# Routing taken into the output projection tile by tile; the norm's row products on VectorE, the scatters alone on GpSimd

**Profile.** The page is one execution under the profiler, slowest core; times in us unless marked ns, Lnnn a source line. Parts: engine busy times, 40 slices in busy tenths (PEclk is TensorE's granted clock), DMA queues, the critical chain, the costliest instruction groups (busy, mean ns, idle before and its releaser), DMA issues. The chain is left out here.

```text
span 2782.0 us, 35412 instructions
## 1 busy us (share of the span) xinstructions
PE 2311.3 (83%) x13331; PEld 2013.5 (72%) x13331; DVE 1810.8 (65%) x1721; ACT 1358.0 (49%) x1283; POOL 337.9 (12%) x224
## 2 busy tenths in 40 slices
PE   6989888678679786578844999999999999999962
PEld 6989778668667675578733787777777778777750
DVE  2217455458663343536445888889889888888848
ACT  2115454263252352123213676777777777777731
POOL 0000102016000000000222011101111111111104
PEclk8889998889877897789956999999999999999985
DMA  3213225661416434174125899999999999999953
GB/s 110 68 45 101 69 73 157 205 186 51 137 45 201 133 111 145 65 235 127 69 108 197 328 372 360 373 368 369 370 375 369 380 360 368 369 369 367 368 217 128
DMA packets 292410, 615.25 MB, mean 221 GB/s; under 512 B 25924, under 2 KB 186096, under 8 KB 258716
## 3 DMA queue, kind: packets, MB, share of 16 engines
q1 hardware_dynamic: 258988, 554.68, 55.4%
q0 software_dynamic: 12112, 34.30, 3.2%
q10 hardware_dynamic: 21216, 24.95, 2.6%
HBM read 549.86 MB, written 66.64 MB: 222 GB/s over the span
## 5 line engine op out<-in xcount | busy, mean ns | idle before, releaser
L2535 DVE TENSOR_TENSOR ew_lo<-ew_raw,ew_hi 128x2048 fp32r<-128x2048 f32 x384 | 874.8, 2288 | 146.0 <-ACT ew_hi L2584 144.9
L2584 ACT CAST ew_hi<-ew_raw 128x2048 fp32r<-128x2048 f32 x384 | 732.9, 1916 | 292.2 <-PE bank L2487 224.5
L363 PE MATMUL bank<-x_hi,p_hi 128*128 128x256 f32 (+1 forms) x1184 | 369.0, 312 | 85.2 <-DVE p_lo L341 61.8
L363 PE MATMUL bank<-x_lo,p_hi 128*128 128x256 f32 (+1 forms) x1184 | 355.8, 300 | 0.0
L363 PE MATMUL bank<-x_hi,p_lo 128*128 128x256 f32 (+1 forms) x1184 | 354.2, 299 | 0.0
L363 PEld LDWEIGHTS bank<-x_hi,p_hi 128*128 128x128 f32 x1184 | 246.9, 209 | 107.4 <-issue 74.6
L2487 PE MATMUL bank<-ew_hi,ex_hi 128*128 128x512 f32 x1024 | 279.5, 395 | 0.4 <-DVE ex_lo L2540 0.4
L2487 PE MATMUL bank<-ew_hi,ex_lo 128*128 128x512 f32 x1024 | 275.5, 391 | 0.0
L2487 PE MATMUL bank<-ew_lo,ex_hi 128*128 128x512 f32 x1024 | 275.0, 391 | 0.0
L363 PEld LDWEIGHTS bank<-x_lo,p_hi 128*128 128x128 f32 x1184 | 246.7, 208 | 1.6 <-issue 1.6
L363 PEld LDWEIGHTS bank<-x_hi,p_lo 128*128 128x128 f32 x1184 | 245.1, 207 | 0.0
(11 more groups left out here) (485 smaller groups left out, 3913.2 us busy)
## 6 DMA issues: line engine op xcount, KB each, us to landing
ew_raw<-in_moe_w SPq DMA_DIRECT2D x384, 1024.0 KB, 7.0
p_raw<-in_w_in SPq DMA_DIRECT2D x74, 512.0 KB
columns<-p_out ACTq DMA_DIRECT2D x74, 260.0 KB, 2.1
pa_w_raw<-in_w_in SPq DMA_DIRECT2D x10, 1024.0 KB
combine_arena<-choice_out SPq DMA_DIRECT2D x4, 2048.0 KB, 13.5
mg_gate<-columns SPq DMA_DIRECT2D x24, 260.0 KB, 4.4
cs_kv<-in_cache_kv_w SPq DMA_DIRECT2D x3, 2048.0 KB, 14.0
rows<-p_rows ACTq DMA_DIRECT2D x20, 256.0 KB, 2.4
```

Source lines behind the costliest of these rows:

```text
L363: last = pe.matmul(out[:, 0:b - a], w[:, i % 3, k, :], x[:, k, a:b], start=(k == 0 and j == 0), stop=(k == KT - 1 and j == 2))
L2535: dve.tensor_tensor(m.w_lo[:, p % RING, :], m.raw[:, p % RAW, :], m.w_hi[:, p % RING, :].bitcast(F32), ALU.subtract).then_inc(s_lo, 1)
L2584: act.copy(m.w_hi[:, p % RING, :], m.raw[:, p % RAW, :]).then_inc(s_hi, 1)
```

**Starting point.**

| | before |
|---|---|
| median time of three runs | 2788.06 us |
| profiled execution, its own time | 2783.66 us |
| its span in the trace | 2782.0 us |
| TensorE busy | 2311.3 us (83%) |
| VectorE busy | 1810.8 us (65%) |
| ScalarE busy | 1358.0 us (49%) |
| GpSimd busy | 337.9 us (12%) |
| granted TensorE clock, mean | 0.895 |

**Computes.**

```python
def _layernorm(x, g, b):
    xf = x.astype(jnp.float32)
    mu = jnp.mean(xf, -1, keepdims=True)
    var = jnp.mean(jnp.square(xf - mu), -1, keepdims=True)
    return ((xf - mu) * lax.rsqrt(var + LN_EPS) * g.astype(jnp.float32) + b.astype(jnp.float32)).astype(x.dtype)
...
def _moe(h, router_w, router_b, w1, b1, w2, b2):
    n_tok, d = h.shape
    logits = (h @ router_w + router_b).astype(jnp.float32)
    top_v, top_e = lax.top_k(logits, TOP_K)
    gates = jax.nn.softmax(top_v, axis=-1)
    ...
    def expert_block(args):
        xe, e = args
        u = xe @ w1[e] + b1[e]
        glu = jnp.minimum(u[..., ::2], SWIGLU_LIMIT)
        lin = jnp.clip(u[..., 1::2], -SWIGLU_LIMIT, SWIGLU_LIMIT)
        act = glu * jax.nn.sigmoid(SWIGLU_ALPHA * glu) * (lin + 1.0)
        return act @ w2[e] + b2[e]
    ...
    return y.astype(h.dtype)
...
def _layer(x, prm, lb, rel_bias, conv_buf, ssm0, hgrn0, kv_bufs):
    ...
    merged = ga * (ya @ prm['w_branch_a']) + gb * (yb @ prm['w_branch_b']) + gc * (yc @ prm['w_branch_c'])
    x = _layernorm(DEEPNORM_ALPHA * x + merged @ prm['w_out'], prm['ln1_g'], prm['ln1_b'])
    f = _moe(x.reshape(n * L, D), prm['router_w'], prm['router_b'], prm['moe_w1'], prm['moe_b1'],
             prm['moe_w2'], prm['moe_b2']).reshape(n, L, D)
    x = _layernorm(DEEPNORM_ALPHA * x + f, prm['ln2_g'], prm['ln2_b'])
    return x, (conv_new, ssm_new, hgrn_new, kv_new[0], kv_new[1], kv_new[2])
```

**Change tried.** The stage `route` is gone. `project_out` now also does the routing: while tile c is projected, TensorE computes the logits of tile c-2 ahead of the first half and the ranks of tile c-2 between the halves, and VectorE chooses the experts of tile c-2, works out the places and the shares. GpSimd scatters a tile's slots when they are known. The product with the gain and the sum with the shift run on VectorE. The split of the experts' first bias lies in `merge`. The first six weight tiles are issued at the start of `experts`, whose memory is taken after the routing. The bodies of `choices`, `places` and `shares` hold the instructions that the loops of `route` held.

```diff
-def merge(nc, m, t, y_d, pj):
+def merge(nc, m, t, y_d, pj, b1d):
...
+                if n == KT + 3:
+                    act.wait_ge(s_b1, 16)
+                    act.copy(b1h, b1r).then_inc(s_b1h, 1)
...
+                if n == KT + 5:
+                    dve.wait_ge(s_b1h, 1)
+                    dve.tensor_tensor(b1l, b1r, b1h.bitcast(F32), ALU.subtract).then_inc(s_b1l, 1)
...
+            sp.wait_ge(s_b1l, 1)
+            sp.dma_start(b1d[:, 0, :], b1h.bitcast(F32)).then_inc(s_b1s, 16)
+            sp.dma_start(b1d[:, 1, :], b1l.bitcast(F32)).then_inc(s_b1s, 16)
+            sp.wait_ge(s_b1s, 32)
...
-        @block.gpsimd
-        def _(pool):
-            pool.wait_ge(s_ld, 64)
-            for c in range(NT):
-                norm.finish(pool, c)
...
-def route(nc, m, t, s_w):
...
-            for k in range(RAW):
-                sp.dma_start(tile_memory(m, k, False), up_tile(t, 0, k)).then_inc(s_w[k], 16)
-            sp.dma_start(b1r[:], t["moe_b1"][0]).then_inc(s_b1, 16)
...
+            def turned(c):
+                R = TILES[c][1]
+                pe.wait_ge(s_n, c + 1)
+                if c >= 1:
+                    pe.wait_ge(s_e2, c)
+                for k in range(KT):
+                    last = pe.transpose(m.bank[:, 6 + k // 4, (k % 4) * 128:(k % 4) * 128 + R], xr[0:R, c, k * 128:(k + 1) * 128], m.ident[0:R, 0:R])
+                last.then_inc(s_t2, 1)
+
+            def logits(c):
+                a, R = TILES[c]
+                pe.wait_ge(s_e2, c + 1)
+                for k in range(KT):
+                    last = pe.matmul(m.bank[0:R, 0, 0:32], m.xT[:, k, a:a + R], rw[:, k, :], start=(k == 0), stop=(k == KT - 1))
+                last.then_inc(s_lg, 1)
+
+            def ranks(c):
+                R = TILES[c][1]
+                pe.wait_ge(s_m, c + 2)
+                if c >= 1:
+                    pe.wait_ge(s_d, c)
+                for b in range(c):
+                    pe.matmul(m.bank[0:R, 1, 0:32], m.ones[:, 0:R], mask[:, b, :], start=(b == 0), stop=False)
+                pe.matmul(m.bank[0:R, 1, 0:32], stri[0:R, 0:R], mask[0:R, c, :], start=(c == 0), stop=True).then_inc(s_rk, 1)
+
+            def half(c, h):
+                a, R = TILES[c]
+                for k in range(KT):
+                    if k % 4 == 0:
+                        pe.wait_ge(s_lo, max(order[("m", c, 0)], order[("w", h, k // 4)]))
+                    for j, (x, w) in enumerate(((m.mg_hi, m.wo_hi), (m.mg_hi, m.wo_lo), (m.mg_lo, m.wo_hi))):
+                        last = pe.matmul(m.bank[0:R, 2 + 2 * (c % 2) + h, :], x[:, k, a:a + R], w[:, h, k, :],
+                                         start=(k == 0 and j == 0), stop=(k == KT - 1 and j == 2))
+                last.then_inc(s_mm, 1)
             for c, (a, R) in enumerate(TILES):
-                for k in range(KT):
-                    last = pe.matmul(m.bank[0:R, 3 + c, 0:32], m.xT[:, k, a:a + R], rw[:, k, :], start=(k == 0), stop=(k == KT - 1))
-                last.then_inc(s_lg, 1)
-            pe.wait_ge(s_m, NT + 1)
-
-            for c, (a, R) in enumerate(TILES):
-                for b in range(c):
-                    pe.matmul(m.bank[0:R, 1, 32 * c:32 * c + 32], m.ones[:, 0:R], mask[:, b, :], start=(b == 0), stop=False)
-                pe.matmul(m.bank[0:R, 1, 32 * c:32 * c + 32], stri[0:R, 0:R], mask[0:R, c, :], start=(c == 0), stop=True)
+                if c >= 2:
+                    pe.wait_ge(s_x, 2 * (c - 1))
+                if c == 2:
+                    pe.wait_ge(s_rt, 64)
+                if c >= 2:
+                    logits(c - 2)
+                half(c, 0)
+                if c >= 2:
+                    ranks(c - 2)
+                half(c, 1)
+                if c >= 1:
+                    turned(c - 1)
+            logits(NT - 2)
+            ranks(NT - 2)
+            turned(NT - 1)
+            logits(NT - 1)
+            ranks(NT - 1)
+            pe.wait_ge(s_x, 2 * NT)
...
+            def choices(c):
+                R = TILES[c][1]
...
+            def places(c):
+                R = TILES[c][1]
+                dve.wait_ge(s_rk, c + 1)
+                link(dve.tensor_tensor(pr[0:R], oh[0:R, c], bmid(m.bank[0:R, 1, 0:32], TOPK), ALU.mult))
...
+            def shares(c):
+                R = TILES[c][1]
...
             for c, (a, R) in enumerate(TILES):
-                link(dve.tensor_tensor(pr[0:R], oh[0:R, c], bmid(m.bank[0:R, 1, 32 * c:32 * c + 32], TOPK), ALU.mult))
-                link(dve.tensor_reduce(rank[0:R], pr[0:R], AX.X, ALU.add))
-                link(dve.scalar_tensor_tensor(df[0:R], if8[0:R, c, 0:TOPK], float(SLOTS_E), rank[0:R], ALU.mult, ALU.add))
-                for p in range(1, PASSES):
-
-                    link(dve.tensor_scalar(ge[0:R], rank[0:R], float(p * SLOTS_E), float((NE - 1) * SLOTS_E), ALU.is_ge, ALU.mult))
-                    link(dve.tensor_tensor(df[0:R], df[0:R], ge[0:R], ALU.add))
-                dve.tensor_copy(dest[0:R, c], df[0:R]).then_inc(s_d, 1)
+                x = xr[0:R, c, :]
+                if c >= 2:
+                    choices(c - 2)
+                for h in range(2):
+                    dve.wait_ge(s_mm, 2 * c + h + 1)
+                    xh = x[:, h * 512:(h + 1) * 512]
+                    dve.scalar_tensor_tensor(xh, xh, ALPHA, m.bank[0:R, 2 + 2 * (c % 2) + h, :], ALU.mult, ALU.add).then_inc(s_x, 1)
+                    if h == 0 and c >= 2:
+                        places(c - 2)
+                        shares(c - 2)
+                dve.wait_ge(s_x, 2 * c + 2)
+                norm.statistics(dve, c)
+                norm.factors(dve, c)
+                norm.finish(dve, c)
+            for c in range(NT - 2, NT):
+                choices(c)
+                places(c)
+            for c in range(NT - 2, NT):
+                shares(c)
+            dve.wait_ge(s_cnt, 1)
...
+            def rest(c):
+                a, R = TILES[c]
+                act.wait_ge(s_t2, c + 1)
+                act.copy(m.xT[:, :, a:a + R], m.bank[:, 6:8, :].rearrange("p b (j q) -> p (b j) q", j=4)[:, :, 0:R]).then_inc(s_e2, 1)
+
+            def powers(c):
+                R = TILES[c][1]
                 act.wait_ge(s_e, c + 1)
                 act.activation(gates[0:R, c], gates[0:R, c], ACT.Exp).then_inc(s_ee, 1)
-            act.wait_ge(s_b1, 16)
-            act.copy(b1h, b1r[:]).then_inc(s_b1h, 1)
-    return table, gates, counts, GT, b1d
-
-
-def experts(nc, m, t, x1d, table, b1d, counts, s_w):
+            for q in start:
+                src, hi, lo = operands(*q)
+                act.copy(hi, src).then_inc(s_hi, 1)
+            for c in range(NT):
+                if c >= 2:
+                    powers(c - 2)
+                norm.root(act, c)
+                norm.scale(act, c)
+                if c >= 1:
+                    rest(c - 1)
+            rest(NT - 1)
+            powers(NT - 2)
+            powers(NT - 1)
+
+        @block.gpsimd
+        def _(pool):
+            def scatter(c):
+                R = TILES[c][1]
+                pool.wait_ge(s_d, c + 1)
+                for k in range(TOPK):
+                    pool.indirect_dma_start(out=table, out_offset=bass.IndirectOffsetOnAxis(ap=dest[0:R, c, k:k + 1], axis=0),
+                                            in_=tok[0:R, c, k, :], in_offset=None).then_inc(s_sc, 16)
+            pool.dma_start(table, t["c_empty"]).then_inc(s_sc, 16)
+            pool.wait_ge(s_sc, 16)
+            pool.wait_ge(s_rt, 64)
+            for c in range(NT):
+                scatter(c)
+            pool.wait_ge(s_sc, 16 * (TOPK * NT + 1))
...
-            bias_rows(sp, 0)
+            for k in range(RAW):
+                sp.dma_start(tile_memory(m, k, False), up_tile(t, 0, k)).then_inc(s_w[k], 16)
+                if k == 0:
+                    bias_rows(sp, 0)
...
+        m.GT = m.sb(ctx, "GT", [NE, T])
+        b1d = nc.dram_tensor("bias_rows", [NE, 2, 2 * FF], F32).ap()
...
-                merge(nc, m, t, y_d, pj)
+                merge(nc, m, t, y_d, pj, b1d)
             with ExitStack() as norm:
                 m.norm_memory(norm)
-                x1d = project_out(nc, m, t)
-        m.GT = m.sb(ctx, "GT", [NE, T])
+                x1d, table, gates, counts, GT = project_out(nc, m, t)
         with ExitStack() as moe:
             m.route_memory(moe)
-            st = Stage(nc, moe, "ew")
-            s_w = [st.sem(f"w{q}") for q in range(RAW)]
-            table, gates, counts, GT, b1d = route(nc, m, t, s_w)
             m.expert_memory(moe)
-            ybuf = experts(nc, m, t, x1d, table, b1d, counts, s_w)
+            ybuf = experts(nc, m, t, x1d, table, b1d, counts)
         with ExitStack() as last:
             m.combine_memory(last)
             combine(nc, m, t, o, x1d, ybuf, gates, GT)
```

(132 more changed lines are left out.)

113 lines of the change are left out of this document (removed).

**After the run.** The edit hardly moved the run time (-0.35%).

The changed kernel takes 2781.19 us (median of 19 runs, 2769.65 to 2792.92), beside 2790.49 us for the kernel before in the same rounds. The ratio is 0.9965, with a 95% interval of 0.9953 to 0.9977: about 9.8 us (6.4 to 13.1 us) faster, where 16 us had been forecast. One of the 19 runs of the kernel before took 11635.92 us and does not count in the ratio.

A forecast was written before the change was run, and what follows sets the result against it. Stages run in sequence behind barriers, so the time from the projection to the first expert counts. 46 - 19 - 6 - 4 - 1 = 16 us faster gives 2772 us, range 2758 to 2784 us.

The forecast's parts named there:

- the tail: From last residual sum to experts' first cast: 80.3 us before, about 34 us left for tiles 3 and 4, removing 46 us.
- The pauses of TensorE: In the projection, logits wait for ScalarE's transposed copy: about 4.4 us still per tile, three tiles, part of 19 us.
- the 19 us: In the projection, three tiles' pauses of about 4.4 us plus 1.5 to 2 us more TensorE work each.
- the lower clock: In the projection, some 6 us more if the pauses bring TensorE's clock to half.
- The weights that are no longer loaded early: At the experts' start, six weight tiles hide partly behind the gathered rows but compete with them: 4 us.
- The bias in the merge: In the merge, the bias split adds about 1 us.
- The way to the slower side: Half clock through three projected tiles, 12 us more each, and missing weights costing about 15 us: near 2800 us.

**Why the prediction was right in direction and range, and too high in the gain.**

**The main cause.** The kernel became faster, 2790.49 to 2781.19 us (ratio 0.9965, 0.9953 to 0.9977), because the stretch between the last residual sum of the projection and the first expert shrank from 80.2 to 30.3 us. Most of the 49.9 us was given back ahead of and behind it: the projection grew from 65.6 to 97.1 us, the first product with an expert's weights came 22.5 instead of 15.3 us after its stage's start, and the merge grew from 135.0 to 139.0 us. 49.9 - 31.5 - 7.2 - 4.0 is 7.2 us, beside 9.8 us timed (6.4 to 13.1). The forecast was 2772 us in a range from 2758 to 2784, that is 46 - 25 - 4 - 1 = 16 us faster. That the result still lies in the range is in part luck: all three losses were larger than forecast, by 6.5, 3.2 and 3.0 us, and the tail gave 3.9 us more than forecast.

**What of the tail.** The prediction took 46 us out of the stretch behind the last residual sum (the tail), and left in it a chain for the last two tiles of 34 us; measured were 49.9 us and 30.3 us. That step was right in kind and 4 us too careful. What it did not see is where the gain comes from. With the routing moved into the projection's stage but wholly behind its loop, the tail was 54.0 us and the projection 65.3 us, and the kernel ran at 0.9953 of the time before (0.9927 to 0.9978). So 26.2 us come from what is left of the change without any overlap (one stage for two, early small loads, scatters tile by tile, the bias split elsewhere; not told apart), and the work inside the loop took 23.7 us out of the tail and put 31.8 us into the projection.

**The pauses of TensorE.** The prediction said that the logits of tile c-2, now computed by TensorE ahead of the projection of tile c, wait for a transposed copy that ScalarE makes only after scaling tile c-1: 4.4 us of pause and 1.5 to 2 us of work in each of three tiles, and 6 us in all for a lower clock: 25 us. The mechanism was right and is shown: with the copy ahead of the scaling on ScalarE, and nothing else changed, the pause fell from 4.60 to 1.19 us, the projection from 97.1 to 81.3 us, and the kernel ran at 0.9914 of the time before instead of 0.9965. The size was off, 31.5 us instead of 25. This is the term that was mis-sized most, and in it the lower clock: the pause was 4.6 us, close to the forecast, but the logits took 3.4 us, not 1.5 to 2, and the half behind them 2.4 us more than 5.5 in the first of the three tiles. Both are the clock: it was 0.50 in the logits and in the first 4.9 us of that half, and with the copy first, where it was 0.93 in the logits, they took 1.90 us. Three pauses of 4.60 us and three times 1.90 us of logits are 19.5 us, so the 19 us held, and about 12 us are left for the lower clock and the short rank products, where 6 were forecast. Over the three tiles the clock was 0.77, 0.84 and 0.78, where the same tiles had 1.00 in the kernel before.

The Trainium skill, in "TensorE: Matmul & The Clock Gate", section "HAM oscillation — how this bites in real kernels", describes this pattern: a wait in each step of a loop that lets the array fall to 1.2 GHz again, so that each step starts cold. The trace agrees: each of the three tiles had its pause of 4.60 us and then its stretch at 0.50. With the pause cut to 1.19 us the stretch was shorter, about 3.1 us, but still there.

**VectorE.** The change also moved the norm's two row products from GpSimd to VectorE, and the prediction gave that no term of its own. This held: with the products back on GpSimd the projection took 97.0 us and the tail 30.4 us, and the ratio was 0.9967 (0.9942 to 0.9991). A product of 128x1024 takes 1.23 us on VectorE and 2.40 us on GpSimd here, but neither the projection nor the tail grows by the difference. The Trainium skill, in "GPSIMD Engine Reference", section "4.1 Engine selection", says that an elementwise operation with two inputs is about two times slower on GpSimd; the trace agrees (2.40 to 1.23 us). In this run the factor was worth nothing that could be measured.

**The weights that are no longer loaded early.** The first six weight tiles are now issued at the start of the expert stage. 4 us were forecast for that, 7.2 us measured. The kernel before with this part alone had its first product at 22.2 us instead of 15.3, and the clip that follows the first expert's eight up tiles came 7.0 us later. The prediction named the competition with the gather but undersized it, since it thought only of the rows and not of the small read ahead of them. Two transfers in a row are slowed: the small read of the slot table took 6.0 us to end the wait for it instead of 2.25, and the gathered rows 10.2 instead of 6.7 us from the gather's issue. To let four of the six weight tiles wait for the gather was no way out: the gathered rows then came 5 us earlier, and the first product 3.7 us later, because ScalarE casts four weight tiles before the rows; and the table read still took 5.8 us, with two weight tiles under way.

The Trainium skill, in "DMA: Bandwidth & Descriptors", section "Queues, rings and completion order", says that each DMA engine takes the queues which have work in turn, a packet at a time, so a transfer on a queue of its own still shares the engines. The trace agrees in that the table and the gather lie on GpSimd's queue and the weights on SyncE's, and both of the former took about 3.6 us longer. That the turns go by packets no run here shows.

**The bias in the merge.** The load and the split of the experts' first bias now lie in the merge. 1 us was forecast for that, and 4.0 us measured. The prediction gave no reason for its 1 us and had nothing for the queue. With this part alone in the kernel before, the merge took 139.9 us instead of 135.0 and the kernel about 4 us more (1.0015, 1.0000 to 1.0031): the merge's own weight loads stand behind the 256 KB in the same queue, and the cast of the fifth weight tile started about 4.0 us later, counted from the merge's first. In the changed kernel it started 1.7 us later; the rest of its 4.0 us, about 2.2 us, stays unexplained.

**The way to the slower side.** The prediction put at near 2800 us the case that TensorE runs at half clock through three whole tiles, 12 us more each, and that the missing weights cost their whole load, 15 us. Its own terms do not give that figure: 2788 - 46 + 19 + 36 + 15 + 1 is 2813 us, and without the 19 it is 2794. Neither condition came. The products were back at full rate 4.9 us after the dense ones had begun again (1383.74 to 1388.6 us in the third tile). The four weight tiles that ScalarE casts ahead of the rows were cast 3.4 us before the rows came, so what was paid is the rows' delay, 7.2 us, and not the load.

**What to carry to other kernels.**

When work of an earlier tile is put into a loop of a busy engine, follow the chain that feeds it through the other engines' program order: here one copy stood behind a scaling that it did not need, and to swap the two gave 15.8 us of stage time (ratio 0.9965 to 0.9914), where the whole change had given 7.2. Price the same work once behind the loop, in the same stage, before it is interleaved; 26 of 50 us came without the interleaving here. And ask of an early load that falls away which small dependent transfers at the stage's start it will now run beside (7 us here), and of a small load that is moved which loads stand behind it in its new queue (1.6 to 4.0 us later at the fifth weight tile here).

**What the runs showed of the hardware.**

- The clock fell after a short pause too. With a pause of only 1.19 us, at a granted clock of 1.00, and then 1.90 us of logits (16 products of 32 columns) at 0.93, the next products still ran at 0.50 and started 0.42 us apart for 3 us (1375.16 to 1378.30 us), where they are 0.23 us apart at full clock; the granted clock of such a tile was 0.90.
- The small read of the slot table, waited for 2.25 us while the DMA engines were 1% busy, was waited for 6.0 and 6.4 us with 6 MB of weights under way in another queue, and 5.8 us with 2 MB.
- The expert loop, which no run changed, took 1123.7 us in one profile and 1128.3 to 1134.4 us in the seven others. Two spans of single profiles therefore could not show a difference of 10 us here; the lengths of the stages that the change touches could.
